# Routing tile 0 alone, with the empty ring as weight buffers, and fewer expert batches per routed tile

**Trace summary.** One profiled execution on the slowest core, in us unless ns is written; L12 is line 12 of the kernel. 1 busy time (PEld: TensorE's weight loads), 2 busy tenths in 40 slices (PEclk: granted clock), 3 DMA queues, 4 the chain that ended last, 5 costly groups with the idle time before them and its releaser, 6 DMA issues. The chain is left out here.

```text
span 5212.8 us, 47007 instructions
## 1 busy us (share of the span) xinstructions
PE 3618.1 (69%) x16009; PEld 1496.5 (29%) x16009; DVE 2384.5 (46%) x7000; ACT 875.1 (17%) x2448; POOL 1167.4 (22%) x1041
## 2 busy tenths in 40 slices
PE   6999999997765865666646655656566665475555
PEld 1444444443443432222212222212222211111111
DVE  1100000000344525576866644657576768566665
ACT  1100000001243011121212211211211211121211
POOL 0000000000000001333433332333333344344443
PEclk9999999998677687888778888888788887777777
DMA  8044324465222356999989999999999999899998
GB/s 288 30 173 143 132 99 172 143 233 195 78 101 89 135 206 258 381 402 400 408 349 400 399 384 382 397 376 408 380 408 379 407 387 405 368 421 421 420 420 345
DMA packets 348372, 1553.58 MB, mean 298 GB/s; under 512 B 29195, under 2 KB 101131, under 8 KB 212180
## 3 DMA queue, kind: packets, MB, share of 16 engines
q0 software_dynamic: 149184, 1082.52, 50.5%
q1 hardware_dynamic: 173462, 419.81, 22.8%
q10 hardware_dynamic: 25520, 48.68, 2.4%
HBM read 1472.96 MB, written 169.67 MB: 315 GB/s over the span
## 5 line engine op out<-in xcount | busy, mean ns | idle before, releaser
L1341 PE MATMUL ex_acc<-ex_UV,ex_diag 64*64 64x512 f32 x8192 | 1286.2, 756 | 879.1 <-ACT ex_diag L1307 878.9
L1222 POOL DMA_INDIRECT ex_UV<-in_peer_uv,expert_idx x1024 | 1156.3, 1129 | 2698.2 <-PE ex_acc L1341 1820.7
L1270 DVE CUSTOM_DVE_ANT_0 ex_UV<-ex_UV,ex_h 128x1024 f32<-128x1024 f32 x1024 | 1240.5, 1223 | 685.1 <-DMA ex_UV<-in_peer_uv,expert_idx 671.3
L401 PE MATMUL z_ps<-win,hT 128*128 128x464 f32 x2688 | 1055.1, 554 | 22.0 <-ACT z_stage L373 12.0
L1341 PEld LDWEIGHTS ex_acc<-ex_UV,ex_diag 64*64 64x64 f32 x8192 | 347.4, 158 | 1719.7 <-issue 1695.8
L401 PEld LDWEIGHTS z_ps<-win,hT 128*128 128x128 f32 x2688 | 510.7, 190 | 556.1 <-issue 535.5
L792 DVE TENSOR_TENSOR mx_x<-mx_G,mx_ab 128x512 f32<-128x512 f32 x8 | 5.5, 684 | 1134.3 <-PE mx_G L640 1134.2
L1471 PE MATMUL rt_G<-rt_w,rt_Tg 128*128 128x512 f32 (+1 forms) x576 | 325.4, 720 | 174.7 <-DMA rt_w<-in_w_out 92.4
L1307 ACT ACTIVATE ex_diag<-ex_eye,ex_w 128x64 f32<-128x64 f32 x1024 | 300.2, 341 | 650.1 <-DVE ex_w L1263 645.5
L1311 ACT ACTIVATE ex_u<-ex_u 128x2 f32<-128x2 f32 x512 | 104.0, 203 | 1620.5 <-DVE ex_u L1276 1592.8
L1471 PE MATMUL rt_G<-rt_w,rt_Tm 128*128 128x512 f32 (+1 forms) x432 | 241.4, 712 | 171.3 <-DMA rt_w<-in_w_branch_b 103.0
(11 more groups left out here) (321 smaller groups left out, 2549.5 us busy)
## 6 DMA issues: line engine op xcount, KB each, us to landing
out_kv_w_sample<-in_cache_kv_w SPq DMA_DIRECT2D x8, 8188.0 KB, 42.2
win<-in_w_in SPq DMA_DIRECT2D x21, 1856.0 KB, 11.4
z_scratch<-z_stage ACTq DMA_DIRECT2D x21, 1856.0 KB
rt_w<-in_w_branch_a SPq DMA_DIRECT2D x36, 1024.0 KB, 16.5
rt_w<-in_w_out SPq DMA_DIRECT2D x36, 1024.0 KB, 18.0
rt_w<-in_peer_wq SPq DMA_DIRECT2D x36, 1024.0 KB, 19.2
ada<-in_ada_w SPq DMA_DIRECT2D x12, 2048.0 KB
mx_z<-z_scratch SPq DMA_DIRECT2D x72, 256.0 KB, 8.9
```

What stands on the lines that cost most here:

```text
L401: last = nc.tensor.matmul(pz[t % NBK][:, 0:W], hT[:, c, t * P:(t + 1) * P], w[u][:, c, :], start=(c == 0), stop=(c == KD - 1))
L1222: pool.indirect_dma_start(out=self.UV[n % RING][:, :], out_offset=None, in_=self.k.i["peer_uv"], in_offset=bass.IndirectOffsetOnAxis(ap=se ...
L1270: nc.vector.tensor_tensor_reduce(out=self.U[r], in0=self.U[r], in1=self.h2[i % 2][:, :], scale=1.0, scalar=0.0, op0=ALU.mult, op1=ALU.add, ...
L1341: last = self.nc.tensor.matmul(self.acc[half][c:c + 64, :], self.dg[rows, r, :], self.V[r][rows, b * 512:(b + 1) * 512], start=(j == 0), s ...
```

**Timings so far.**

| what | value |
|---|---|
| median of two runs | 5218.29 us |
| profiled execution, its own time | 5214.55 us |
| its span | 5212.8 us |
| VectorE busy | 2384.5 us (46%) |
| TensorE matmul busy | 3618.1 us (69%) |
| GpSimd busy | 1167.4 us (22%) |
| gather queue (software dynamic) | 1082.52 MB, 50.5% of 16 engines' span |
| the other large queue (hardware dynamic) | 419.81 MB, 22.8% |
| gathers: 1,024, one issue | 1129 ns mean |

**Computes.**

```python
merged = sigmoid(gza) * (o_a @ w_branch_a) + sigmoid(gzb) * (o_b @ w_branch_b)
x = x + g1 * (merged @ w_out)
h2 = rms_norm(x, norm2_g) * (1 + sc2) + sh2
q = (h2 @ w_q).reshape(t, 8, 2, 64)
s1, s2 = einsum(q[:, :, 0], k1), einsum(q[:, :, 1], k2)
v1, i1 = top_k(s1, 16); v2, i2 = top_k(s2, 16)
sc, ci = top_k(v1[..., :, None] + v2[..., None, :], 16)
e = take(i1, ci // 16) * 128 + take(i2, ci % 16)
gate = softmax(sc)
a = gelu(einsum('td,thkd->thk', h2, u[e]))
out = einsum('thk,thkd->td', gate * a, v[e])
x = x + g2 * out
```

**Change tried.** Tile 0's two halves are now laid one after the other, and host steps begin with tile 1's first half (22 of them). A tile whose halves both stand in the order gets 34 host steps, where it had 40; a first half alone gets 22, where it had 32 in the second routing stage and none for tile 0 in the first. The mixers of the second half lose the host step behind "rope". In the first routing stage the eight ring buffers serve as weight buffers beside the two of the stage, for the 14 pieces of tile 0; GpSimd starts to gather only when those pieces have been used. All buffers get their first piece at the stage's start. What is not hosted in these stages is left to the last stage.

```diff
@@ mixer_order
         if u + 2 < end:
-            order += [("rope", u + 2)] + hosted
+            order += [("rope", u + 2)]
@@ route_order
-        slots = 40 if heads and tails else 32 if heads else 24
-        hosted = batch is not None
+        if batch is None and i > T0:
+            order += spread(tails, i - 1, 1)[0]
+            tails, batch = (), 0
+        slots = 34 if heads and tails else 22 if heads else 24
         for a, b in zip(spread(heads, i, slots), spread(tails, i - 1, slots)):
             order += a + b
-            if hosted:
+            if batch is not None:
                 order.append(("host", batch))
                 batch += 1
-        if batch is None and i > T0:
-            batch = 0
     return order, batch
@@ merge_and_route
-    w_l = [k.sem(f"{tag}w_loaded{b}") for b in range(WB)]
+    alone = batch is None
+    w_l = [k.sem(f"{tag}w_loaded{b}") for b in range(WB + RING if alone else WB)]
...
+        wide = host.UV if alone else []
+        buffers = wt + [t[:, :].rearrange("p (c n) -> p c n", n=512) for t in wide]
+        home = [(p + WB) % (WB + RING) if alone and p < PIECES else p % WB for p in range((T1 - T0) * PIECES)]
+        turns = [home[:p + 1].count(home[p]) for p in range(len(home))]
+        following = [next((n for n in range(p + 1, len(home)) if home[n] == home[p]), None) for p in range(len(home))]
...
             def _(pool):
+                if alone:
+                    pool.wait_ge(s["w_used"], PIECES)
                 host.pool(pool, batch)
...
                 def load_piece(p):
-                    sp.dma_start(wt[p % WB][:, :, :], piece_source(p)).then_inc(w_l[p % WB], 16)
+                    sp.dma_start(buffers[home[p]][:, :, :], piece_source(p)).then_inc(w_l[home[p]], 16)
...
-                for p in range(WB):
+                firsts = [p for p in range(len(home)) if turns[p] == 1]
+                for p in firsts[:4]:
                     load_piece(p)
                 load_gz(T0)
+                for p in firsts[4:]:
+                    load_piece(p)
                 load_x(T0)
...
-                    elif (step, i) in pieces and 0 < pieces[step, i] <= NT * PIECES - WB:
+                    elif (step, i) in pieces and pieces[step, i] > 0 and following[pieces[step, i] - 1] is not None:
                         sp.wait_ge(s["w_used"], pieces[step, i])
-                        load_piece(pieces[step, i] - 1 + WB)
+                        load_piece(following[pieces[step, i] - 1])
...
                 def product(step, i, bank, T, off, n, low):
                     p, R = pieces[step, i], rows_of(i)
-                    pe.wait_ge(w_l[p % WB], 16 * (p // WB) + 16)
+                    pe.wait_ge(w_l[home[p]], 16 * turns[p])
                     for c in range(4):
                         kc = 4 * low + c
-                        last = nc.tensor.matmul(G[0:R, bank, :], T[:, off + kc, 0:R], wt[p % WB][:, c, :], start=(kc == 0), stop=(kc == n - 1))
+                        last = nc.tensor.matmul(G[0:R, bank, :], T[:, off + kc, 0:R], buffers[home[p]][:, c, :], start=(kc == 0), stop=(kc == n - 1))
                     last.then_inc(s["w_used"], 1)
```

**Predicted.** The prediction took transfers to bound the kernel from about 2,200 us, so only idle transfer time could be gained: about 80 us after against 100 before, 20 us off 5218.29 us, giving 5,197 us (5,160 to 5,230).

**Outcome.** Change in run time: +1.1%.

The change made the kernel slower: 5274.35 us (median of two runs, 5274.06 to 5274.65) against 5218.29 us, a ratio of 1.0107 with a 95% interval from 1.0064 to 1.0151. The spans of the two profiles are 5272.9 and 5212.8 us, 60 us apart.

A forecast was written before the change was run, and what follows sets the result against it.

The forecast's parts named there:

- Fewer batches in mixers and later tiles: Mixers and routed tiles after the first: gathers left to the last stage cost the same there, so 0 us gained.
- tile 0's part: Head of first routing stage: tile 0's halves apart, pieces streaming; gathers begin 75 us earlier, mostly paid back, 20 us gained.
- The contrary case: Routing of tiles: thinner batches let the ring run dry, 2% of some 2,300 us more idle, about 5,240 us; slower by over 2%: 0.02.
- The sum: Idle transfer time around the first routing stage's head: about 80 us after against 100 before, 20 us gained.
- nearly always busy: From about 2,200 us on: transfer engines hardly idle, their bytes set the end, 2.5 us per 1 MB gather.
- The earlier start of the search: Tile 0's key search: streamed pieces cut some 30 us, so it begins near 1,910 instead of 1,941.00.

**Why the prediction was wrong.**

The forecast was 5,197 us (5,160 to 5,230); the kernel took 5,274.

- **The step that failed: "Fewer batches in mixers and later tiles only move gathers into the tail at the same price, so they add nothing."** The thinner batches are the main cause of the outcome: put alone into the kernel before, without tile 0's part, they made it slower by a ratio of 1.0114 (1.0083 to 1.0145), as much as the whole change (1.0107). The prices are not the same. A gather (1 MB of expert rows) costs 2.57 us in the last stage, where transfers set the pace (share 1.01 from 4,600 to 4,800 us); taken out of the routing of tiles 4 to 8 it gave back 2.03 us, out of the mixers 1.90 us.
- **Why the prices differ.** A routed tile has waits of its own: in tile 5 of the changed kernel TensorE stands 19.91 us for a weight piece, the ring of eight gather buffers is not emptied, and the transfer share falls to 0.11 for 8 us. Most of these waits stay when gathers are taken out: for tiles 5 to 8 166 us against 187 us before. With a third weight buffer they were 43 us with the old batches and 92 us with the thinner ones, the transfer share was 1.00 to 1.01, and taking gathers out of these tiles gave back 2.54 to 2.66 us each, the full price. This is read from one profile of each kernel. In the times the thinner batches cost 46 us with three weight buffers and 60 us (43 to 76) with two, which is no clear difference.
- **How far this cause reaches.** With 34 host steps (slots for an expert batch) instead of 40 in the tiles whose two halves share the order, as the only change, the ratio was 1.0053 (1.0031 to 1.0076), about half of the loss. The rest, by subtraction, is in the mixers and tile 4's first half; its cause stays open.
- **The contrary case named the course and priced it too low.** It said that the ring would run dry and took 2% of 2,300 us, about 5,240. The transfer share fell from 0.97 to 0.94 in routing 4 to 8 and from 0.98 to 0.95 in the mixers. The sum gave the case no term, as it took the transfers to be "nearly always busy" from 2,200 us on; a mean share of 0.97 still held the waits, and these lower what one gather less gives back.
- **Tile 0's part took the course forecast, but its size was misread.** The first gather was expected near 1,955 and came at 1968.8 instead of 2029.2 us. The earlier start of the search was sized by VectorE's idle 31.85 us before its first merge, as if all of that were waiting for weights. In the kernel before TensorE made products for some 23 us of it and waited 8.1 us for pieces, and the search came 18 us earlier where some 30 were forecast. A gain of 20 us was expected. With the batches put back to 40 and the rest of the change kept, the kernel was faster by a ratio of 0.9971 (0.9946 to 0.9995), 3 to 28 us, 9 us by the medians. In the changed kernel the idle transfer time from 1,850 to 2,200 us fell by 7 us where 20 were counted.
- **The wait for weights was looked for at tile 0 only.** It is far longer where weights arrive beside gathers: 187 us for tiles 5 to 8 before, some 47 us a tile, against 11.5 us in the whole first half of tile 0.

**What to carry to other kernels.**

When work is moved from one stage to another, price it in both: the time that a stage gives back per piece taken out is not its time per piece where a part of the stage's length is waiting of its own. Here fillers belonged where the waits are: a gather taken out of the mixers or of routing 4 to 8 gave back some 2 us, and cost 2.57 us in the last stage, whose transfer share was 1.01 over most of its length. If a wait recurs in every tile, shorten the wait first: one more weight buffer in the kernel before was worth 2.1%, more than any spread of the batches tried here (at best 0.4%, with 46 host steps).

**What the runs showed of the hardware.**

A weight piece of 1 MB, requested by SyncE, landed after a median of 5.8 to 7.8 us while tile 0 was routed before the gathers began, and after 14.6 to 21.2 us while tiles 5 to 8 were routed and gathers were in flight, both in the kernel before. The Trainium skill says in "DMA: Bandwidth & Descriptors", section "Issuing engines are not separate DMA queues", that transfers started by different engines run on the same 16 DMA engines and interleave; these numbers agree with it. So, in this kernel, how early a piece is asked for must be counted with the gathers in flight.

The wait of TensorE in tile 5 cost more than its length. In the window from 3,370 to 3,390 us, which it fills almost whole, the granted clock was 0.57, close to the lower of its two levels (1.2 of 2.4 GHz); the next eight matmuls took 5.98 us, where eight of the same form had taken 3.70 us shortly before the wait.
